# Five of eight input slots of stick-breaking attention in pair form

### Which function is being tuned?

```python
proj = h @ w_in                       # 256 x 1024 @ 1024 x 2560
q, k, v, gate_b, gate_c, conv_h, pool_in = split(proj)
z = q @ k.T / 8                       # 8 heads of 64
log_keep = where(key < query, log_sigmoid(-z), 0)
between = reversed_cumsum(log_keep) - log_keep
a = where(key < query, exp(log_sigmoid(z) + between), 0)
attn = a @ v
conv = gate_b * causal_conv3(gate_c * conv_h)
pool = (trailing_mean(pool_in) - pool_in) @ pool_w * pool_scale
m = concat(attn, conv, pool) @ w_out
```

### What was edited?

Slots 2 to 6 are done in pair form, with `gate_banks` (even slots) and `up_banks` (odd slots) as their two-bank targets. Slots 7 to 9 stay in column form, in the banks of `up_banks`.

- PE: `gemm_pair` takes a function that is called between its wide and its narrow matmuls. For slot 4 that is the wait for slot 3's evacuation and the first logits. `pair_slot(j)` for j above 2 waits for all evacuations up to slot j - 2.
- ACT: `slot_side(j)` copies the low side out of PSUM into `rope_sw` or `rope_t`, buffers of the retention that stand free here. The copies of slots 2 and 3 stand ahead of `high(b + 5)` and `high(b + 6)`, that of slot 4 between Abs and `high(b + 7)`, those of slots 5 and 6 ahead of `high(b + 8)` and `high(b + 9)`.
- DVE: `slot_out(j)` of slots 2 to 6 waits for that copy, adds the high side from PSUM to it in SBUF, waits for its own addition (`link`), and scales from SBUF.

```diff
+        sides_of = [buf[:, :].rearrange("p (a b) -> p a b", a=2) for buf in (rope_sw, rope_t)]
 ...
-            def gemm_pair(n, banks, at=None):
+            def gemm_pair(n, banks, at=None, between=lambda: None):
 ...
+                between()
                 for j in range(2):
                     for k in range(KD):
                         c = k * SC + j * P
 ...
-                    for j in (2, 3):
-                        gemm_cols(b + j, next_bank())
+                    e0 = evacs[0] - 2
+                    pair_banks = (gate_banks, up_banks)
+
+                    def pair_slot(j, between=lambda: None):
+
+                        if j > 2:
+                            pe.wait_ge(evac, e0 + j - 1)
+                        evacs[0] += 1
+                        gemm_pair(b + j, pair_banks[j % 2], between=between)
+
+                    def first_logits():
+
+                        pe.wait_ge(evac, evacs[0] - 1)
+                        logits((0, 1))
 ...
-                    bank = next_bank()
-                    half_slot(4, 0, bank)
-                    pe.wait_ge(evac, evacs[0] - 1)
-                    logits((0, 1))
-                    half_slot(4, 1, bank)
-                    gemm_cols(b + 5, next_bank())
-                    gemm_cols(b + 6, next_bank())
+                    pair_slot(2)
+                    pair_slot(3)
+                    pair_slot(4, first_logits)
+                    pair_slot(5)
+                    pair_slot(6)
 ...
+                        outs = 4 + N_RET + 3 + N_STICK * sticks
+
+                        def slot_side(j):
+
+                            sc.wait_ge(slot_done, b + j + 1)
+                            if j >= 4:
+                                sc.wait_ge(evac, outs + j - 1)
+                            act_fn(sides_of[j % 2], (gate_parts, up_parts)[j % 2][:, :, 1, :], ACT.Copy).then_inc(s_side, 1)
+
+                        slot_side(2)
                         high(b + 5)
+                        slot_side(3)
                         high(b + 6)
 ...
-                        logs((0, 1), lambda: high(b + 7))
+                        def fourth():
+
+                            slot_side(4)
+                            high(b + 7)
+
+                        logs((0, 1), fourth)
+                        slot_side(5)
                         high(b + 8)
+                        slot_side(6)
                         high(b + 9)
 ...
-                            src = gemm_bank[(outs + j) % 2][:, :].rearrange("p (a b) -> p a b", a=2)
+                            if j < 7:
+                                ve.wait_ge(s_side, 5 * sticks + j - 1)
+                                src = sides_of[j % 2]
+                                link(v.tensor_tensor(src, (gate_parts, up_parts)[j % 2][:, :, 0, :], src, ALU.add))
+                            else:
+                                src = gemm_bank[(outs + j) % 2][:, :].rearrange("p (a b) -> p a b", a=2)
```

More of the change, by code:

```diff
@@ L256, in build @@
         qk_ready, qk_turned, qk_T = sem("qk_ready"), sem("qk_turned"), sem("qk_T")
+        s_side = sem("s_side")
         s_z, s_abs, s_ln, s_lk = sem("s_z"), sem("s_abs"), sem("s_ln"), sem("s_lk")
```

### What does the profiler show before the change?

How to read it: one execution, slowest core, us unless ns; L and a number is a source line. 1 busy time by engine, 2 the same in 40 slices (tenths; PEclk the granted TensorE clock), 3 DMA queues, 4 the chain that set the end, 5 groups by cost and what they waited for, 6 DMA issues and landing times.

```text
span 1903.0 us, 27792 instructions
## 1 busy us (share of the span) xinstructions
PE 1894.3 (100%) x10665; PEld 1649.5 (87%) x10665; DVE 1284.7 (68%) x1327; ACT 1019.0 (54%) x1186; POOL 185.2 (10%) x161
## 2 busy tenths in 40 slices
PE   9999999999999999999999999999999999999998
PEld 8888899888888888888888889988888888988887
DVE  6866766766666677766676666776667666666665
ACT  5545664544554457644454446564455455655453
POOL 2700122100000000100010001210001000221000
PEclk9999999999999999999999999999999999999999
DMA  8655554655565543565566555365656556546552
GB/s 300 230 187 181 196 178 140 204 187 183 192 213 184 197 145 122 194 200 185 189 203 197 196 187 194 134 210 184 198 177 205 189 182 198 190 143 196 191 189 98
DMA packets 262277, 355.27 MB, mean 187 GB/s; under 512 B 9025, under 2 KB 230721, under 8 KB 262210
## 3 DMA queue, kind: packets, MB, share of 16 engines
q1 hardware_dynamic: 258754, 341.76, 54.9%
q0 software_dynamic: 3456, 12.58, 1.8%
HBM read 353.27 MB, written 1.05 MB: 186 GB/s over the span
## 4 chain that ended last, share of the span: by engine, by line
PE 98%; DVE 1%; issue 0%; ACT 0%; POOL 0%; DVEq 0%; POOLq 0%; ACTq 0%
PE down L596 30%; PE gate_banks L471 15%; PE up_banks L471 14%; PE gate_banks L476 8%; PE up_banks L476 7%; PE up_banks L538 5%; PE up_banks L455 4%; PE up_banks L456 3%; PE up_banks L457 3%; PE up_banks L544 2%; PE gate_banks L636 1%; PE gate_banks L666 0%; PE up_banks L486 0%; PE up_banks L488 0%; PE up_banks L487 0%
## 5 line engine op out<-in xcount | busy, mean ns | idle before, releaser
L1518 DVE TENSOR_TENSOR w_lo<-raw,w_hi 128x2048 fp32r<-128x2048 f32 x309 | 706.3, 2288 | 289.8 <-ACT w_hi L1089 289.8
L1089 ACT ACTIVATE w_hi<-raw 128x2048 fp32r<-128x2048 f32 (+1 forms) x321 | 610.9, 1903 | 212.9 <-PE down L596 177.4
L471 PE MATMUL gate_banks<-h_both,w_hi 128*128 128x512 f32 x1280 | 305.8, 391 | 0.0
L471 PEld LDWEIGHTS gate_banks<-h_both,w_hi 128*128 128x128 f32 x1280 | 235.6, 188 | 46.0
L471 PE MATMUL up_banks<-h_both,w_hi 128*128 128x512 f32 x1152 | 273.9, 390 | 0.0
L596 PE MATMUL down<-w_hi,m_hi 128*128 128x512 f32 x832 | 269.1, 394 | 0.0
L596 PE MATMUL down<-w_lo,m_hi 128*128 128x512 f32 x832 | 265.4, 390 | 0.0
L596 PE MATMUL down<-w_hi,m_lo 128*128 128x512 f32 x832 | 265.1, 390 | 0.0
L471 PEld LDWEIGHTS up_banks<-h_both,w_hi 128*128 128x128 f32 x1152 | 215.6, 188 | 44.7
L596 PEld LDWEIGHTS down<-w_hi,m_lo 128*128 128x128 f32 x832 | 156.2, 188 | 33.3
L596 PEld LDWEIGHTS down<-w_lo,m_hi 128*128 128x128 f32 x832 | 156.2, 188 | 33.0
(11 more groups left out here) (250 smaller groups left out, 2113.3 us busy)
## 6 DMA issues: line engine op xcount, KB each, us to landing
raw<-in_ffn_w_gu SPq DMA_DIRECT2D x88, 1024.0 KB, 5.1
raw<-in_ffn_w_down SPq DMA_DIRECT2D x88, 1024.0 KB, 4.9
raw<-in_ffn_w_gate SPq DMA_DIRECT2D x44, 1024.0 KB, 5.3
raw<-in_ffn_w_up SPq DMA_DIRECT2D x44, 1024.0 KB, 5.3
raw<-in_w_in SPq DMA_DIRECT2D x20, 1024.0 KB, 5.4
raw<-in_ret_w_in SPq DMA_DIRECT2D x13, 1024.0 KB, 5.2
raw<-in_w_o SPq DMA_DIRECT2D x8, 1024.0 KB, 4.9
raw<-in_w_out SPq DMA_DIRECT2D x8, 1024.0 KB, 4.9
```

What stands on the lines that cost most here:

```text
L471: mm(banks[:, j * 2 * S:(j + 1) * 2 * S], w_hi[:, r, c:c + P], h_both[:, k, :, :].rearrange("p a b -> p (a b)"), start=(k == 0), stop=(k = ...
L1089: act_fn(w_hi[:, r, 0:width], raw[:, r, 0:width], ACT.Copy).then_inc(hi_ready, 1)
L1518: v.tensor_tensor(w_lo[:, r, 0:width], raw[:, r, 0:width], w_hi[:, r, 0:width].bitcast(f32), ALU.subtract).then_inc(lo_ready, 1)
```

### How fast was the old version?

| | |
|---|---|
| median of 3 runs | 1905.36 us |
| profiled execution | 1904.86 us |
| its span, first to last instruction | 1903.0 us |
| PE busy | 1894.3 us (100%) |
| DVE busy | 1284.7 us (68%) |
| ACT busy | 1019.0 us (54%) |
| POOL busy | 185.2 us (10%) |
| mean DMA rate | 187 GB/s |
| granted TensorE clock, mean over the span | 1.000 |
| first stick-breaking layer, input slots 2 to 9 | 1163.84 to about 1220 us |
| second stick-breaking layer, the same | 1629.43 to about 1686 us |

### What did the forecast say?

PE, busy 100% of the span, was taken as the bound. Per layer 2.6 us of new waiting less 1.05 us saved costs 1.55 us, twice 3.1 us, making 1908.5 us from 1905.36; range 1906.2 to 1910.5.

### Did it help?

Run time stayed within half a per cent, up by 0.18%.

The changed kernel takes 1908.95 us (median of 17 runs, 1908.16 to 1909.26), the kernel before 1905.4 us (17 runs beside them, 1904.76 to 1905.7). The ratio is 1.0018 with a 95% interval of 1.0012 to 1.0025: slower by 3.55 us. The interval leaves out no change, though the size lies at the edge of the 0.2% that the prediction called the same. The profiled execution took 1908.58 us with a span of 1906.7 us, 3.7 us more than before.

What follows compares the result with a forecast made beforehand.

Steps and rivals of the forecast that it cites:

- 1, copy of slot 4: ACT, after slot 4: slot 4 ends three savings earlier, at 1182.26, and its copy starts at 1182.45.
- What PE saves: PE, slots 2 to 6: a pair takes 5.54 us against 5.75, saving 1.05 us per layer, 2.1 us in two.
- Slots 2 and 3 covered: Evacuations of slots 2 and 3 finish before PE needs them, with 1.4 us left, so they cost no PE time.
- Step 2: ACT: slot 5's copy queues behind the Ln and starts at 1190.57, although slot 5 is done since about 1187.8.
- Step 3: DVE waits for slot 5's copy: pair_keep(0) starts at 1192.53 instead of 1190.13, low(b+8) at 1196.52 instead of 1194.12.
- Step 4: PE at pair_sums(0): 1.3 us of waiting, plus 0.2 to 0.3 us for pair_keep(1).
- Step 5: DVE, slot_out(6): the scaling meets POOL's sum and ends at 1200.40, not 1200.14; the addition is not held.
- The rival in which POOL holds DVE longer: Scaling in slot_out(6): POOL's sum starts when it is due, layer loses 2.17 us, 1909.7 us; chance 0.14.
- Step 6: PE restarts 0.15 us after pair_min(1) ends; second logits at 1202.42, 1.55 us later per layer than before.
- The granted clock: PE's waits lower its clock from 2.4 to 1.2 GHz, some 4.5 us longer per layer, about 1917 us; chance 0.03.
- the small saving: PE: the pair form saves only 0.04 us per slot in this layer, giving 1909.5 us; chance 0.03.

Runs made afterwards that it cites:

- the kernel with both moves: Changed kernel with low(b+8) last on DVE, pair_keep ahead of slot_out(5), and POOL's trailing sums waiting for pair_min(1); 1903.62 us.
- the kernel with the early copy: Changed kernel with slot 5's ACT copy placed between the Exp and the Ln instead of behind the Ln; 1905.46 us.
- the reordered kernel: Changed kernel with only DVE's order changed: pair_keep ahead of slot_out(5), low(b+8) behind pair_min(1); 1904.07 us.

### Why was the prediction right?

The sign, the place and nearly the size came out as worked; 1908.5 us was forecast and 1908.95 us measured. On the clock of the changed trace (0.30 us later at the layer's entrance) the steps stand so:

| step | predicted, + 0.30 | measured |
|---|---|---|
| 1, copy of slot 4 | 1182.75 | 1182.83 |
| 2, copy of slot 5, behind the Ln | 1190.87 | 1190.92 |
| 3, its addition | 1191.51 | 1191.63 |
| 3, pair_keep(0) | 1192.83 | 1192.96 |
| 3, low(b+8) | 1196.82 | 1196.96 |
| 5, pair_min(0) | 1200.62 | 1200.76 |
| 6, second logits | 1202.72 | 1202.85 |

- *What PE saves.* Mis-sized by a little: a pair takes 5.56 us here, not the 5.54 us of the earlier trace rows, and the layer saves 0.93 us (the kernel with both moves), not 1.05. By the end of slot 4, which starts the chain, that is 0.06 us. The Trainium skill's spacing (TensorE: Matmul & The Clock Gate, "Wait — 56ns, not 53.3ns?") would have left 0.2 us per layer; the measured 0.93 us decides against it for these matmuls.
- *Slots 2 and 3 covered.* Right: no wait at the first logits, and the kernel with these pairs and slot 4's alone is 0.53 us shorter in the layer, nearly the 0.56 us of three slots. The evacuations that slots 3 to 6 wait for were microseconds old, not seconds as the prediction has it.
- *Step 2, the queue on ACT.* Right, and shown from both sides: with the copy ahead of the Ln the layer is 1.78 us shorter than in the changed kernel, with one more copy 0.48 us longer.
- *Step 3, DVE behind it.* Right, with 0.07 us more between the start of the copy and the addition (0.71 us, not the 0.64 of the earlier trace rows). With the 0.06 above this is the 0.13 us by which the second logits came late.
- *Step 4, the first wait.* Predicted 1.3 us and 0.2 to 0.3 us for pair_keep(1). Slot 6 ended at 1193.76 by the rows, pair_sums(0) began at 1195.10, 1.34 us later; the two pair_sums take 3.77 us (1195.10 to 1198.87) in place of 3.43, so 0.34 us.
- *Step 5, POOL.* Right: the scaling took 0.96 us for the predicted 0.95, and taking POOL away gave 0.28 us. The addition beside POOL took 0.68 us, as assumed from the earlier trace rows. The rival in which POOL holds DVE longer did not happen: POOL began right behind low(b+8), as argued.
- *Step 6, the restart.* 1202.70 to 1202.85: the 0.15 us assumed. The half slot and the logits' wait are 3.98 us (1198.87 to 1202.85) in place of 3.05.

The new waiting is 1.34 + 0.34 + 0.93 = 2.61 us for the predicted 2.6; less 0.93 us saved it leaves 1.68 us for 1.55. The two layers together lost 3.38 us for the forecast 3.1, which is 0.28 us more. The profiled execution came out 0.58 us above its forecast (1908.58 against 1908.0); the other 0.30 us is the later entrance, which no step of mine covers. It is already there ahead of any changed instruction, and no run isolates it, so I leave it open. Between the medians the gap is 0.45 us. The granted clock stayed at 1.00 through both waits (1188 to 1206 us, and 1655 to 1673 us in the second layer): that rival falls, as does the small saving.

What the prediction did not see is what the order on DVE is worth. It named low(b+8) in the chain and priced it, but did not ask whether the logits need it, nor whether pair_keep has to stand behind slot_out(5). Neither is needed, and with both moved the same pairs are a gain of 0.83 us per layer. Neither move was run alone. An estimate from the rows of the changed kernel says that low(b+8) alone would not have made the gain: the waits at the two pair_sums (1.34 and 0.34 us) come from pair_keep, which stands ahead of it, and they are more than the 0.93 us saved.

### What carries over to other kernels?

Where one engine is busy to the last per cent, a shorter form for it is worth only what the engines behind it can follow: trace the moved evacuation through the in-order queues it enters, and compare the cover left at the next consumer (here 1.75 us) with what is put into that chain. Then ask of every instruction in the chain whether the consumer behind it needs it: here two that it doesn't (slot_out(5) ahead of pair_keep, low(b+8) ahead of pair_min) were moved together, and the loss became a gain. A timing of 0.1% shows little of this, while the length of a layer in the trace, which agreed within 0.02 us between the two layers of each kernel, told the terms apart.

### What was not expected of the hardware?

In these rows the meeting of DVE and POOL goes by who starts first and by where the operands lie. A scaling with two SBUF inputs that began while POOL's sum ran ended 0.55 to 0.56 us after POOL's end in four places: at 1199.88 (0.96 us), in the kernel with the early copy at 1198.41 (0.96 us), and in the reordered kernel at 1195.89 and 1197.96 (1.25 and 1.22 us). Alone it took 0.69 us. With the start 0.11 us ahead of POOL it took 0.69 us, and POOL's sum 1.48 us instead of 1.03. An addition with one input in PSUM was not held beside POOL (0.68 us at 1199.16). POOL's copy of two columns took 2.09 us beside low(b+8), a DVE operation of the addition's kind with both inputs in SBUF, and 0.18 us beside the addition in the reordered kernel (1195.41). The Trainium skill (SBUF — State Buffer, "Who interferes with whom") says that a DVE instruction with two SBUF inputs contends with a GpSimd instruction that reads SBUF, and that the order of issue decides who blocks. These rows agree, with both orders seen.
